# Modulation products of layer 1 on VectorE in a two-layer encoder step, with two modulation rows

**Profile.** How to read it: one execution, slowest core, us unless ns; L and a number is a source line. 1 busy time by engine, 2 the same in 40 slices (tenths; PEclk the granted TensorE clock), 3 DMA queues, 4 the chain that set the end, 5 groups by cost and what they waited for, 6 DMA issues and landing times.

```text
span 1639.6 us, 27649 instructions
## 1 busy us (share of the span) xinstructions
PE 1409.7 (86%) x10157; PEld 1137.0 (69%) x10165; DVE 1028.2 (63%) x1445; ACT 864.5 (53%) x1545; POOL 453.6 (28%) x362
## 2 busy tenths in 40 slices
PE   5799999987938999999936999999796599999980
PEld 2688877755727777888826888887475478878870
DVE  1665543235466989898857544443554489978885
ACT  3334355452126777888834344443432178778862
POOL 1011011110014665666510000000000166656650
PEclk9799999998958999999977999999898699999995
DMA  9356633242046989999971345432704289999974
GB/s 312 111 180 198 205 120 111 72 169 78 21 190 227 346 340 347 363 372 386 385 250 52 106 144 159 140 112 73 229 17 181 79 330 379 370 352 368 371 303 174
DMA packets 167822, 357.59 MB, mean 218 GB/s; under 512 B 20770, under 2 KB 82978, under 8 KB 159026
## 3 DMA queue, kind: packets, MB, share of 16 engines
q1 hardware_dynamic: 155380, 331.94, 56.9%
q0 software_dynamic: 12352, 24.40, 4.1%
HBM read 340.56 MB, written 33.54 MB: 228 GB/s over the span
## 4 chain that ended last, share of the span: by engine, by line
PE 69%; DVE 11%; DMA 8%; issue 5%; ACT 4%; SPq 1%; DVEq 1%; POOLq 0%; ACTq 0%; POOL 0%
PE bank L606 17%; PE bank L608 15%; PE bank L607 15%; DMA ring<-in_w_down 4%; PE bank L317 3%; DVE ring_r L2107 3%; DMA mod_rows<-ada_row 2%; PE bank L1545 2%; PE bank L1583 2%; PE bank L2394 1%; PE bank L692 1%; PE bank L759 1%; PE bank L1560 1%; DMA ring<-in_w_ada 1%; ACT work_r L2100 1%
## 5 line engine op out<-in xcount | busy, mean ns | idle before, releaser
L607 PE MATMUL bank<-ring_r,arena_r 128*128 128x512 f32 x816 | 323.1, 396 | 0.0
L2107 DVE TENSOR_TENSOR ring_r<-ring,work_r 128x1024 fp32r<-128x1024 f32 x102 | 182.3, 1813 | 18.5 <-ACT work_r L2100 17.9
L606 PE MATMUL bank<-ring_r,hT_r 128*128 128x384 f32 x512 | 192.1, 375 | 0.0
L607 PEld LDWEIGHTS bank<-ring_r,arena_r 128*128 128x128 f32 x816 | 156.4, 192 | 30.5
L2107 DVE TENSOR_TENSOR ring_r<-ring,arena_r 128x1024 fp32r<-128x1024 f32 x96 | 145.8, 1551 | 43.7 <-ACT arena_r L2100 43.7
L608 PE MATMUL bank<-ring_r,work_r 128*128 128x384 f32 x512 | 172.9, 338 | 0.0
L607 PE MATMUL bank<-ring_r,hT_r 128*128 128x384 f32 x512 | 172.6, 337 | 0.0
L2107 DVE TENSOR_TENSOR ring_r<-ring,hT_r 128x1024 fp32r<-128x1024 f32 x108 | 148.2, 1399 | 23.0 <-ACT hT_r L2100 22.2
L2100 ACT ACTIVATE arena_r<-ring 128x1024 fp32r<-128x1024 f32 x128 | 127.9, 1052 | 52.3 <-DMA ring<-in_w_down 52.2
L2100 ACT ACTIVATE hT_r<-ring 128x1024 fp32r<-128x1024 f32 x144 | 146.3, 1054 | 17.3 <-DMA ring<-in_w_gate 12.4
L2100 ACT ACTIVATE work_r<-ring 128x1024 fp32r<-128x1024 f32 x136 | 139.0, 1060 | 10.2 <-DMA ring<-in_w_up 9.7
(11 more groups left out here) (357 smaller groups left out, 2905.6 us busy)
## 6 DMA issues: line engine op xcount, KB each, us to landing
ring<-in_w_gate SPq DMA_DIRECT2D x136, 512.0 KB, 6.7
ring<-in_w_up SPq DMA_DIRECT2D x136, 512.0 KB, 7.0
ring<-in_w_down SPq DMA_DIRECT2D x68, 1024.0 KB, 8.6
bc<-in_w_ada SPq DMA_DIRECT2D x40, 1024.0 KB, 7.1
bc<-in_w_in_even SPq DMA_DIRECT2D x64, 192.0 KB, 3.9
bc<-in_w_in_odd SPq DMA_DIRECT2D x64, 192.0 KB, 3.5
arena<-moe_out SPq DMA_DIRECT2D x8, 1024.0 KB
ring<-in_w_ada SPq DMA_DIRECT2D x3, 2048.0 KB, 14.9
```

The lines of the kernel that those rows point to most:

```text
L606: nc.tensor.matmul(acc, rows_hi, w_hi, start=first, stop=False)
L607: nc.tensor.matmul(acc, rows_hi, w_lo, start=False, stop=False)
L2107: dve.tensor_tensor(r32(piece(m_low[v], q)), piece(m_low[v], q), f32(piece(m_high[v], q)), ALU.subtract).then_inc(MO[f"lo_{c}"], 1)
```

**Timings so far.**

| what | value |
|---|---|
| median of 3 runs | 1650.82 us (1649.38 to 1661.42) |
| the profiled execution's own time / its span | 1641.32 us / 1639.6 us |
| TensorE busy | 1409.7 us, 86% |
| VectorE busy | 1028.2 us, 63% |
| ScalarE busy | 864.5 us, 53% |
| GpSimd busy | 453.6 us, 28% |
| chain that ended last | TensorE 69%, VectorE 11%, DMA 8%, issue 5%, ScalarE 4% |

**Computes.**

```python
for l in range(2):
    mod = silu(c) @ w_ada[l] + b_ada[l]
    sh1, sc1, g1, sh2, sc2, g2 = split(mod, 6)
    h = rmsnorm(x, norm_mix[l]) * (1 + sc1) + sh1
    out, rows = mixer(l, h, past)        # layer 0: differential and stick-breaking; layer 1: forgetting attention
    x = x + g1 * out                     # out = mixed @ w_out
    h = rmsnorm(x, norm_ffn[l]) * (1 + sc2) + sh2
    x = x + g2 * moe(h, w_router, b_router, w_gate[l], w_up[l], w_down[l])   # 16 experts, top 2 in one group of 4
y = rmsnorm(x, norm_final)
```

**Change tried.** Layer 1's chunks 16 to 23: VectorE multiplies the 128x512 slice k of w_ada by the column of silu(c) and adds it up in two accumulators, one for each group; eight small products with a selecting matrix then add them up over the partitions. The chunk is summed by TensorE one head pair later. The modulation row becomes two rows in turn, with the bias load ahead of the store. The stage end after the experts is taken out, the last down product uses banks 2 and 3, the low pieces of the output projection's second block come before the gains, and in layer 1 the gains come before the first low pieces.

```diff
-        ada_row = sb("ada_row", [2, CB])
+        ada_row_both = sb("ada_row", [DEC + 2, CB])
+        ada_row = [ada_row_both[0:2, :], ada_row_both[DEC:DEC + 2, :]]
...
+            pool.memset(row_sel[:, DEC:DEC + 1], 1.0)
...
             for h in range(2):
-                sp.wait_ge(AD["mv"], 2 * c - 1 + h)
+                if c <= 16:
+                    sp.wait_ge(AD["mv"], 2 * c - 1 + h)
+                else:
+                    sp.wait_ge(AD["acc"], 16 * (c - 17) + 8 * (h + 1))
...
-        def ada_bias(sp, l, c, b):
-
-            sp.wait_ge(AD["stored"], 16 * c)
-            sp.dma_start(ada_row[:, :], a["b_ada"][l, bass.ds(b * CB, CB)].partition_broadcast(2)).then_inc(AD["bias"], 16)
+        def ada_bias(sp, l, c, b, stored):
+
+            sp.wait_ge(AD["stored"], 16 * stored)
+            sp.wait_ge(AD["bias"], 16 * c)
+            sp.dma_start(ada_row[c % 2], a["b_ada"][l, bass.ds(b * CB, CB)].partition_broadcast(2)).then_inc(AD["bias"], 16)
...
-            sp.dma_start(mod_rows[l, :, bass.ds((b - 1) * CB, CB)], ada_row[:, :]).then_inc(AD["stored"], 16)
+            sp.dma_start(mod_rows[l, :, bass.ds((b - 1) * CB, CB)], ada_row[(c - 1) % 2]).then_inc(AD["stored"], 16)
...
+        ada_acc = [bc_flat[:, 7168:7680], wf[:, :, :].rearrange("p a b -> p (a b)")]
+
+        def ada_accumulate(dve, c, ks):
+
+            for k in ks:
+                if k % 4 == 0:
+                    dve.wait_ge(AD[f"w{k // 4}"], 16 * c + 16)
+                if k == 0 and c >= 17:
+                    dve.wait_ge(AD["spread"], c - 8)
+                w = ada_w[k // 4][:, k % 4, :]
+                for r in range(2):
+                    if k == 0:
+                        ins = dve.tensor_scalar(ada_acc[r], w, silu_c[:, k, r:r + 1], None, ALU.mult)
+                    else:
+                        dve.wait_ge(AD["acc"], 16 * (c - 16) + 2 * k + r - 1)
+                        ins = dve.scalar_tensor_tensor(out=ada_acc[r], in0=w, scalar=silu_c[:, k, r:r + 1], in1=ada_acc[r],
+                                                       op0=ALU.mult, op1=ALU.add)
+                    ins.then_inc(AD["acc"], 1)
+
+        def ada_sum(pe, c, acc):
+
+            pe.wait_ge(AD["acc"], 16 * (c - 15))
+            for r in range(2):
+                for q in range(4):
+                    last = nc.tensor.matmul(acc[32 * q:32 * q + 32, 0:AW], row_sel[:, DEC - r:2 * DEC - r], ada_acc[r][:, AW * q:AW * (q + 1)],
+                                            start=r == 0, stop=r == 1)
+            last.then_inc(AD["spread"], 1)
...
+            if c < 16:
+                dve.wait_ge(AD["mv"], 2 * c + 2)
+            else:
+                dve.wait_ge(AD["spread"], c - 7)
             dve.wait_ge(AD["bias"], 16 * c + 16)
-            ada_rows(dve, ada_row, acc).then_inc(AD["row"], 1)
+            ada_rows(dve, ada_row[c % 2], acc).then_inc(AD["row"], 1)
...
             fuse_load(sp, 0, 1)
             chunk_load(ada_chunk(0, 0))
+            chunk_bias(ada_chunk(0, 0))
             for i in range(NB):
                 if i + 2 < NB:
                     fuse_load(sp, 0, i + 2)
                 if i == NB - 1:
                     out_load_block(sp, 0, 0)
                     out_load_block(sp, 0, 1)
+                if i >= 1:
+                    chunk_store(ada_chunk(i - 1, 1))
                 if i < N_DIFF:
                     chunk_load(ada_chunk(i, 1))
-                    chunk_rest(ada_chunk(i, 0))
+                    chunk_bias(ada_chunk(i, 1))
+                    chunk_store(ada_chunk(i, 0))
                 if i + 1 < NB:
                     chunk_load(ada_chunk(i + 1, 0))
-                chunk_rest(ada_chunk(i, 1))
-            chunk_rest(16)
+                    chunk_bias(ada_chunk(i + 1, 0))
+            chunk_store(ada_chunk(NB - 1, 1))
...
             sp.wait_ge(FG["dve"], FG_DVE["rest"])
+            ada_load(sp, 1, 16, 4)
             for i in range(NB):
                 store(i)
                 if 1 <= i < NB - 2:
                     fuse_load(sp, 1, i + 2)
-                ada_load(sp, 1, i + 16, i + 4)
                 if i == NB - 1:
                     out_load_block(sp, 1, 0)
                     out_load_block(sp, 1, 1)
-                if i >= 1:
-                    ada_store_before(sp, 1, i + 16, i + 4)
-                ada_bias(sp, 1, i + 16, i + 4)
+                if i >= 2:
+                    ada_store_before(sp, 1, i + 15, i + 3)
+                ada_bias(sp, 1, i + 16, i + 4, max(16, i + 15))
                 if 1 <= i < NB - 1:
                     past(i + 1)
+                if i + 1 < NB:
+                    ada_load(sp, 1, i + 17, i + 5)
+            ada_store_before(sp, 1, 23, 11)
...
-                    fuse_product(pe, 1, n, 4, 5)
+                    fuse_product(pe, 1, n, 4, 6)
                     if i + 1 < NB:
                         turn_rest(i + 1)
                     else:
                         out_product(pe, 1, 0, 0, OUT_KS[1][4:6])
-                    fuse_product(pe, 1, n, 5, 7)
+                    fuse_product(pe, 1, n, 6, KD)
                     values(u)
                     if i == NB - 1:
+                        pe.wait_ge(AD["row"], 23)
+                        ada_sum(pe, 23, bank[7])
...
-                    fuse_product(pe, 1, n, 7, KD)
                 else:
                     scores(u + 1)
-                    k = 4 if t == 0 else 2
                     if t == NT - 1:
                         fuse_product(pe, 1, n, 0, KD)
                     else:
-                        fuse_product(pe, 1, n, 0, k)
+                        fuse_product(pe, 1, n, 0, 4)
                     turn(u)
                     if t == NT - 1:
                         fuse_product(pe, 1, n + 1, 0, 4)
                     else:
-                        fuse_product(pe, 1, n, k, 6)
+                        fuse_product(pe, 1, n, 4, KD)
                     if i == NB - 1 and t == NT - 1:
                         out_product(pe, 1, 0, 0, OUT_KS[1][0:4])
                     values(u)
-                    if t == 1:
-                        ada_matvec(pe, i + 16, bank[7])
-                    if t < NT - 1:
-                        fuse_product(pe, 1, n, 6, KD)
+                    if t == 0 and i >= 1:
+                        ada_sum(pe, i + 15, bank[7])
...
-            act.preload_act_table_set("natural_log_exp_and_others")
             for q in range(4):
                 fuse_high(act, 1, 0, q)
+            act.preload_act_table_set("natural_log_exp_and_others")
...
+            row_gains(dve, 1)
             for q in range(4):
                 fuse_low(dve, 1, 0, q)
-            row_gains(dve, 1)
...
+            ADA_KS = (((), (0, 1), (2, 3), (4, 5), (6, 7)), ((), (0, 1, 2, 3), (4, 5, 6, 7), (), ()))
...
-                    if t == 3:
-                        ada_add(dve, i + 16, bank[7])
+                    if t == 3 and i >= 1:
+                        ada_add(dve, i + 15, bank[7])
                     normed(u + 1)
+                    ada_accumulate(dve, i + 16, ADA_KS[i == NB - 1][t])
...
                         maxima(u + 1)
+                    ada_accumulate(dve, i + 16, ADA_KS[i == NB - 1][t])
...
+            for i in range(9, 12):
+                out_low(dve, l, i)
+            if l == 1:
+                ada_add(dve, 23, bank[7])
             dve.wait_ge(AD["ffn"], 80 * (l + 1))
             for grp in range(2):
                 scale = scale_shift(name, NT * grp)[0]
                 dve.scalar_tensor_tensor(out=scale, in0=scale, scalar=1.0, in1=norm_ffn[0:(P, DEC)[grp], :],
                                          op0=ALU.add, op1=ALU.mult).then_inc(s["gain"], 1)
-            for i in range(9, 12):
-                out_low(dve, l, i)
...
+                accs = bank[2:4] if last_down else bank[4:6]
...
-            phase_end("pe", pe)
...
-            split_high(act, "d", last + 1, 0, 1, 2, 3, last_down=l)
+            split_high(act, "d", last + 1, 0, 1, last_down=l)
+            act_high_before(last + 1)
+            split_high(act, "d", last + 1, 2, 3, last_down=l)
             results_before(last, last_1)
-            act_high_before(last + 1)
-            results_before(last + 1, last)
-            phase_end("act", act)
...
-            split_low(dve, "d", last + 1, 0, 2, 3, last_down=True)
+            split_low(dve, "d", last + 1, 0, last_down=True)
             act_low_before(last + 1)
-            phase_end("dve", dve)
+            split_low(dve, "d", last + 1, 2, 3, last_down=True)
...
-            rows_out_before(last + 1)
-            phase_end("pool", pool)
+            rows_out_before(last + 1, ahead=True)
...
```

More of the change, by code:

```diff
@@ L157, in encoder_step @@
         now_out = sb("now_out", [P, 1], I32)
+        now_last = sb("now_last", [P, 1], I32)
+        row_sel = sb("row_sel", [P, 2 * DEC])
         item_expert = sb("item_expert", [1, MAX_ITEMS], I32)
@@ L191, in encoder_step @@
         for l in range(2):
```

(66 more changed lines are left out.)

**Outcome.** Slower: a run takes 1.5% more time than it did.

| kernel | median | against the kernel before |
|---|---|---|
| before | 1647.88 us, 20 runs | |
| changed | 1671.28 us, 20 runs | 1.0149, 95% interval 1.0123 to 1.0176 |

The change makes the kernel about 1.5% slower: 23 us by the medians.

What follows compares the result with a forecast made beforehand. The prediction took TensorE to bound layer 1's attention. Its terms, attention -2, output projection -10, modulation rows -5, expert stage's end -5 and very end -1, summed to -23 us, so 1628 us, range 1613 to 1642.

Steps and rivals of the forecast that it cites:

- The step that failed: Layer 1's attention: TensorE, busy 99.5 of 100 us, sets the pace; VectorE's added work fits its idle time on average.
- All of the change outside layer 1's products: Layer 0 and the stage ends: output projection -10, two modulation rows -5, expert stage's end -5, very end -1 us.
- VectorE's sums: Layer 1's attention: VectorE's accumulation costs 3 us in tight 7 us units and 6 us in the last head pair.
- Layer 1's attention on average, -11 us from TensorE and 3 given back: Eight small products replace 32, taking 11 us off TensorE; 7 us units getting 2.4 us more on VectorE give back 3.
- VectorE's size, 9.5 us a chunk: Layer 1's attention: 16 VectorE operations of about 0.6 us a chunk, against roughly 20 us idle per head pair.
- Last head pair, +6 us: Layer 1's attention: two accumulation bursts of nearly 5 us, little TensorE filler, chain through VectorE's maxima: +6 us.
- Two modulation rows, -5 us: Store and bias load, 6.87 us and more, leave the chain between product and addition; TensorE idles little there: -5 us.
- Output projection of layer 0, -10 us: Last three low pieces no longer stand behind the 8.11 us norm_ffn load and 2.35 us of gains: -10 us.
- The expert stage's end, -5 us: After the first expert stage, the phase end (5.01 us in GpSimd's queue), gains and low pieces leave the path: -5 us.
- The way to the other side: Layer 1's attention: in-order VectorE delays every maximum, half of 76 us shows, about 1655 us; slower by over 1%: 0.06.

Runs made afterwards that it cites:

- the four kernels of the experiments: Edits to the changed kernel: w_ada load behind projection weights, 1615.09 us; sums on 8 columns, 1653.27; layer 1's attention as before, 1613.81; moved load with narrow sums, 1599.95.

**Why the prediction was wrong.**

The forecast was 1628 us, within 1613 to 1642; the kernel took 1671.28 us. The main cause is the order of the sync queue in layer 1's attention. The change issues the load of the next w_ada chunk ahead of the row stores and the projection weights. The second half of that load waits for VectorE's last accumulations, 15.69 us in the queue, and everything behind it waits along: the projection weights went out 17.8 us into the head pair. ScalarE, in order, idled 11.96 us in front of them with the next exponential waiting behind, and TensorE stood still behind that, 48.4 us in five head pairs. A head pair went from 35.0 to 45.7 us (mean of those five). With that load alone moved behind the weights, the head pair took 33.8 us and the kernel 1615.09 us: by the medians 56 us less than the changed kernel and 30 less than the kernel before on the same chip (23 by the ratio of 0.986, interval 0.979 to 0.993).

The step that failed is the one that TensorE sets the pace of this stage and stays fed if VectorE's added work fits its idle time. It asked whether the work fits an engine, and never what the new wait of the load would hold back, so that wait stood in the sum with nothing. The diff showed it: `ada_load` at the end of the loop, its wait on VectorE's count of accumulations, and `fuse_load` (the projection weights) behind it in the next round.

With the load moved the kernel gains 30 us where 23 were forecast, and its 1615.09 us lie inside the range, near its lower end. That it comes so close is in part luck: two further terms were too small, with opposite signs. All of the change outside layer 1's products was put at 21 us and measured 31 (interval 20 to 40); for VectorE's sums it gave back 9 us, and they cost some 15 (1615.09 against 1599.95 us with narrow sums).

Point by point (a period is the stretch from one head pair to the next; "narrow sums" are multiply-adds on 8 of 512 columns, with the rest of each sum left out):

- **Layer 1's attention on average, -11 us from TensorE and 3 given back.** Right in mechanism and size once the queue is in order: the stage's first six periods took 199.2 us with the load moved, against 207.6 before, -8.4; with narrow sums as well they took 195.4, so the full sums cost 3.8 there. The eight small products took 0.57 us at the full clock, where the forecast had 0.45, and 1.01 at the lower one. In the changed kernel the six periods were 51.3 us longer, from the late weights.
- **VectorE's size, 9.5 us a chunk.** It measured 9.9: busy 25.4 against 15.45 us in a head pair.
- **Last head pair, +6 us.** Right in mechanism, too small: from the seventh period's start to the output projection's sample product the kernel took 76.5 us before and 87.9 with the load moved, +11.4, and 75.6 with narrow sums as well. In the changed kernel itself it was +9.
- **Two modulation rows, -5 us.** The last modulation product of layer 0's attention started at 365.11 us before and at 358.76 in the changed kernel, -6.4. In the four kernels of the experiments, the same program up to here, it was -5.9 to -12.0.
- **Output projection of layer 0, -10 us.** From that product to the first normed tile it took 39.7 us before and 32.8 in the changed kernel, -6.9; in the other four -7.9 to -9.5. What left the path is the low pieces behind the gains; the load of norm_ffn stayed on it in those four, with 8.1 to 9.7 us.
- **The expert stage's end, -5 us.** From the eviction of the last item's result to the first combination it took 15.36 us before (838.93 to 854.29) and 8.63 after (821.43 to 830.06), -6.7; in the other four 8.4 to 8.6.
- **The way to the other side.** The forecast named VectorE delaying the maxima, 1655 us. With narrow sums and the queue as the change has it the kernel took 1653.27 us, still 8 us above the kernel before, so that was not what made it slower; a late load behind an in-order wait was, and it was not named.

With layer 1's modulation products put back on TensorE, in the old queue order, and the rest of the change kept, the kernel took 1613.81 us against 1645.13. VectorE's products, with the queue in order, were worth nothing that could be measured (1615.09 us): they gain 8.4 us in six periods and lose 11.4 in the last stretch. Whether a finer spread of the sums in the last head pair would keep the gain wasn't tried.

**What to carry to other kernels.**

When work moves from one engine to another, the waits of the loads that feed it move too: list what stands behind each of them in the same queue, and put the load whose buffer comes free last behind the loads whose data is needed first. A late operand can stop work that has nothing to do with it, where that work stands behind it on the same engine, as in ScalarE's 11.96 us here; so a prefetch for a later step can stop the step at hand. Idle time on average says little for a stretch with no filler, such as the last turn of a pipelined loop: cost that one by its own chain.

**What the runs showed that was not expected.**

The granted clock of TensorE fell with the waits: 1.00 in the 35 us head pairs of the kernel before, 0.85 to 0.89 in the 45 to 47 us ones of the changed kernel, and 1.00 again with the load of w_ada moved behind the projection weights. The windows behind the 9.41 us pause in the changed kernel show where:

```profile
988.00:993.00 5.00, 5.00 (x24) 3.39 (x17) 2.19 (x5) 1.24 (x4) 0.00 (x0) 0.52 0.15 43
993.00:998.00 5.00, 5.00 (x34) 3.83 (x32) 2.73 (x6) 1.88 (x4) 0.00 (x0) 1.00 0.00 0
```

TensorE came back from the pause at the lower level of 1.2 GHz and was at 2.4 GHz again from about 993 us on. At the lower level its products of 384 columns started 0.32 us apart, at the full one 0.17. So a wait for weights also costs in the products that follow: TensorE's busy time in a head pair was 34.8 to 36.2 us, against 33.3 with the load moved, for the same 310 instructions.

The multiply-add of 128x512 float32 on VectorE was put at 0.6 us, half of one on 1024 columns; it took 741 ns, with 0.66 us from start to start.
